# Heads, attention outputs and fourteen output-projection tiles turned by transposing DMAs instead of TensorE

### What does this kernel compute?

```python
h    = rmsnorm(x, g_mix)                             # x (8, 2048, 2048) f32
u, c_gate, b_gate, q, k, v, q_m = split(h @ w_in)    # 512 x3, 1024 x3, 512
y_conv = rmsnorm(b_gate * causal_conv3(c_gate * u), g_conv_out)
# 8 heads; q, k: two maps of 64 dims, QK-norm, partial rotary; v of 128 dims
a      = softmax(q1 k1^T) - lam * softmax(q2 k2^T)   # causal
y_diff = rmsnorm(a @ v, g_sub) * (1 - lam_init)
y_mem  = rmsnorm(cross_attention(q_m, rmsnorm(mem) @ w_mem_kv), g_mem_out)  # 4 heads, 256 keys
x  = x + concat([y_conv, y_diff, y_mem]) @ w_o
hf = rmsnorm(x, g_ffn)
return x + (silu(hf @ w_gate) * (hf @ w_up)) @ w_down     # hidden 5632
```

### What was edited?

The turns of the 80 head tiles (`qT`), of the 32 attention outputs (`yT`) and of the normed rows of tiles 0 to 13 (`fT`) become `dma_start_transpose` on SyncE's queue, from SBUF to SBUF. For heads and outputs the destination is that of the former VectorE copy, which goes. For the rows the gain stays a VectorE multiply, now in place on SBUF; tiles 8 to 13 share one buffer `turned`. Tiles 14 and 15 are still turned by TensorE. The conv scalings `cf` stand 6 us later in the list and the second load of rows 5.5 us later, T7 and T4 are summed beside tile 10 instead of 9, and T1 and T3 after the last group of the last tile. Cut to its core:

```diff
--- before.py
+++ after.py
@@ -27,6 +27,7 @@
+DMA_ROWS = 14
...
@@ -173,21 +175,12 @@
             self.put("hnv", n, b, q, prev)
             self.give(b, "tmp", n)
 
-        def turned():
-            b2, was2 = self.take()
-            self.pe(4 * T128, "qT", n, b2, was2, q)
-
-            def copied():
-                self.put("QTc", n, b2)
-                self.give(b2, "QT", n)
-
-            self.later(0.3, copied)
-
         self.put("hn0", n, b, q, prev)
         self.later(1.3, gained)
         self.later(3.3, lambda: self.put("hn2", n, q))
         self.later(5.3, lambda: self.put("hn3", n, q, prev))
-        self.later(7.6, turned, True)
+        self.slot_of[n] = q
+        self.later(6.4, lambda: self.put("QTc", n, q))
 
     def tile(self, hp, t, uqk, uv):
         n = 16 * hp + t
@@ -316,10 +309,10 @@
                             self.later(1.0, lambda: self.put("cr", tg))
                             for i in range(4):
                                 self.later(1.1, lambda i=i: self.put("cl", 4 * tg + i))
-                                self.later(6.0 + 0.9 * i, lambda i=i: self.put("cf", 4 * tg + i))
+                                self.later(12.0 + 0.9 * i, lambda i=i: self.put("cf", 4 * tg + i))
                             if tg == 3:
                                 self.later(1.2, lambda: self.put("rl", 0))
-                                self.later(10.0, lambda: self.put("rl", 1))
+                                self.later(15.5, lambda: self.put("rl", 1))
 
                     self.later(0.4, summed)
 
@@ -346,13 +339,17 @@
                 self.give(b, "ob", (t, cg))
                 if n == 3:
                     self.later(0.9, lambda: self.put("on", t))
-                    if t < NT - 1:
+                    if t < DMA_ROWS:
+                        self.later(6.0, lambda: self.put("fT", t))
+                        for g in range(2):
+                            self.later(17.5 + 0.2 * g, lambda g=g: self.put("fTc", t, g, None))
+                    elif t < NT - 1:
                         for g in range(2):
                             self.later(6.6 + 0.2 * g, lambda g=g: turned(g), True)
 
             def turned(g):
                 b, was = self.take()
-                self.pe(8 * T128, "fT", t, g, b, was)
+                self.pe(8 * T128, "fP", t, g, b, was)
 
                 def copied():
                     self.put("fTc", t, g, b)
@@ -485,20 +482,18 @@
             return
 
         def turned():
-            b, was = self.take()
-            self.pe(4 * T128, "yT", h, gp, b, was)
-
-            def copied():
-                self.put("yc", h, gp, b)
-                self.give(b, "yc", (h, gp))
-                if h == 7:
-                    self.turned_to = gp + 1
-
-            self.later(0.4, copied)
+            self.put("yT", h, gp)
+            if h < 6:
+                self.later(6.0, lambda: self.put("yS", h, gp))
+            elif h == 7:
+                self.later(6.0, lambda: landed(gp + 1))
+
+        def landed(n):
+            self.turned_to = n
 
         self.later(4.6, lambda: self.put("en", hp, hh, gp))
         self.later(6.6, lambda: self.put("ev", hp, hh, gp))
-        self.later(9.2, turned, True)
+        self.later(8.0, turned)
 
     def whole(self):
         for blk, ui in ((6, 0), (7, 1), (8, 2)):
@@ -749,6 +745,9 @@
         steps, before, last_of = plan.steps, plan.before, plan.last_of
         NST = len(steps)
         unit_step = {(d[1], d[2]): j for j, d in enumerate(steps) if d[0] == "m"}
+
+        def landed(n):
+            return of("QT%d" % plan.slot_of[n], n)
 
         def tsl(t):
             return slice(t * 128, (t + 1) * 128)
@@ -832,12 +831,6 @@
                         ins = pe.matmul(bank(bk, 256), lhsT=hT[:, kc, tsl(n % 16)], rhs=w[:, kc, :], start=(kc == 0), stop=(kc == 15))
                     if k0 == 8:
                         ins.then_inc(*up("vp", n))
-                elif kind == "qT":
-                    n, bk, was, q = a
-                    pe.wait_ge(*of("qb", n))
-                    if was:
-                        pe.wait_ge(*of(*was))
-                    turn(qbs[q], bk, 4).then_inc(*up("qT", n))
                 elif kind == "scores":
                     for b in sorted(a[0]):
...
@@ -858,7 +852,8 @@
                         continue
                     _, hp, hh, g, s = steps[j]
                     if s == 0:
-                        pe.wait_ge(*of("QT", 16 * hp + 2 * g + 1))
+                        pe.wait_ge(*landed(16 * hp + 2 * g))
+                        pe.wait_ge(*landed(16 * hp + 2 * g + 1))
                     QKT = QKTs[hp % 2]
                     for kk in range(2):
                         q0 = 128 if (s == g and kk == 1) else 0
@@ -897,11 +892,6 @@
                                 ins = pe.matmul(bank(4 + qt, 129, m * 129), lhsT=pt[:, c0:c0 + 128], rhs=Vx[:, kt, hh, :],
                                                 start=(kt == 0 and m == 0), stop=(kt == 2 * g + qt and m == 1), skip_group_check=True)
                     ins.then_inc(*up("pv", j))
-                elif kind == "yT":
-                    h, gp, bk, was = a
-                    pe.wait_ge(*of("y", (h, gp)))
-                    pe.wait_ge(*of(*was))
-                    turn(ysb[gp % 2], bk, 4).then_inc(*up("yT", (h, gp)))
                 elif kind == "cp":
                     j, tg, part, k0, bk, was, ui = a
                     if k0 == 0:
@@ -964,8 +954,8 @@
                             pe.wait_ge(*of("mx0_%d" % (t // 4)))
                             pe.wait_ge(*of("mx1_%d" % (t // 4)))
                             pe.wait_ge(*of("cf", t + 3))
-                            pe.wait_ge(*of("yc", (6, t // 4)))
-                            pe.wait_ge(*of("yc", (7, t // 4)))
+                            pe.wait_ge(*of("yT%d" % (t // 4 % 2), (6, t // 4)))
+                            pe.wait_ge(*of("yT%d" % (t // 4 % 2), (7, t // 4)))
                         pe.wait_ge(*of(*was))
                     w = WO[24 + cg if k0 < 8 else 28 + cg]
...
@@ -1192,7 +1182,7 @@
                     elif t == 9:
                         act.wait_ge(*of("y", (7, 3)))
                     if t > 1:
-                        act.wait_ge(*of("fT", (t - 2, 1)))
+                        act.wait_ge(*of("fT%d" % (t % 2), t - 2))
                     act.activation(out=normed(t), in_=rows[t % 2], func=AF.Square, accum_out=stx[t % 2][:, 0:1]).then_inc(*up("a_own"))
                     act.wait_ge(*now("a_own"))
                     rsqrt(stx[t % 2][:, 1:2], stx[t % 2][:, 0:1], float(D), "fr", t)
@@ -1275,12 +1265,13 @@
                 dve.tensor_tensor(out=dst, in0=a, in1=b, op=op).then_inc(*up(name, key))
 
             def scaled(t, g, bk, name, key):
-                if t == 8:
-                    dve.wait_ge(*of("fT", (7, 1)))
-                elif t > 8:
+                dst = hT[:, 8 * g:8 * g + 8, tsl(t)] if t < 8 else turned2[g]
+                if t < DMA_ROWS:
+                    dve.wait_ge(*of("fT%d" % (t % 2), t))
+                else:
                     dve.wait_ge(*of("h2s%d" % g, t - 1))
-                dve.wait_ge(*of("fT", (t, g)))
-                dve.tensor_tensor(out=hT[:, 8 * g:8 * g + 8, tsl(t)] if t < 8 else turned2[g], in0=bankb(bk).rearrange("p (k t) -> p k t", k=8),
+                    dve.wait_ge(*of("fT", (t, g)))
+                dve.tensor_tensor(out=dst, in0=dst if t < DMA_ROWS else bankb(bk).rearrange("p (k t) -> p k t", k=8),
                                   in1=c_gffn[:, 8 * g:8 * g + 8].unsqueeze(2).to_broadcast([128, 8, 128]), op=ALU.mult).then_inc(*up(name, key))
 
             def weight_sum(kb, name):
@@ -1342,22 +1333,9 @@
                     else:
                         dve.wait_ge(*of("tmp", n))
                     if prev is not None:
-                        dve.wait_ge(*of("qT", prev))
+                        dve.wait_ge(*landed(prev))
                     dve.tensor_tensor(out=groups(qbs[q], ng), in0=groups(tmps[q], ng),
                                       in1=st8s[q][:, 8:8 + ng].unsqueeze(2).to_broadcast([128, ng, nd]), op=ALU.mult).then_inc(*up("qb", n))
-                elif kind == "QTc":
-                    n, bk = a
-                    hp, t = n // 16, n % 16
-                    dve.wait_ge(*of("qT", n))
-                    if hp in (2, 3) and t == 0:
-                        dve.wait_ge(*of("sc", last_of[hp - 2]))
-                    if hp == 4:
-                        if t % 4 == 0:
-                            dve.wait_ge(*of("sc", unit_step[t // 4 - 2, 7]) if t > 4 else of("mv", (1, 1)))
-                        dst = QmT[:, t // 4 % 2, :, tsl(t % 4)]
-                    else:
-                        dst = QKTs[hp % 2][:, :, tsl(t)]
-                    dve.tensor_copy(dst, bankb(bk)[:, 0:512].rearrange("p (j t) -> p j t", j=4)).then_inc(*up("QT", n))
                 elif kind == "ones":
                     dve.wait_ge(*of("xb", NT - 1))
```

(72 more changed lines are left out.)

### What did one profiled run look like?

How to read it: one execution, slowest core, us unless ns; L and a number is a source line. 1 busy time by engine, 2 the same in 40 slices (tenths; PEclk the granted TensorE clock), 3 DMA queues, 4 the chain that set the end, 5 groups by cost and what they waited for, 6 DMA issues and landing times.

```text
span 2925.8 us, 46547 instructions; the slowest of 8 cores (2912.0 to 2925.8 us)
## 1 busy us (share of the span) xinstructions
PE 2813.0 (96%) x16564; PEld 1385.2 (47%) x16564; DVE 1432.5 (49%) x2604; ACT 701.5 (24%) x1207; POOL 266.5 (9%) x482
## 2 busy tenths in 40 slices
PE   3999999999999899999999999999999999999999
PEld 2655555545544444444444444444444444444444
DVE  4855565444555334466666661200466666650000
ACT  3555556445444321111111110000011111100000
POOL 2421112111100011100000000000000000000000
PEclk9999999999999899999999999999999999999999
DMA  7443032310343464444444447666544444455664
GB/s 183 130 86 55 12 57 47 51 27 5 55 84 95 126 178 163 147 81 86 87 87 87 87 87 166 137 135 131 110 86 86 87 86 87 87 116 96 132 130 119
DMA packets 84847, 284.79 MB, mean 97 GB/s; under 512 B 23696, under 2 KB 38032, under 8 KB 57744
## 3 DMA queue, kind: packets, MB, share of 16 engines
q0 software_dynamic: 24192, 171.98, 34.7%
q1 hardware_dynamic: 60432, 109.83, 11.1%
HBM read 408.66 MB, written 45.09 MB: 155 GB/s over the span
## 4 chain that ended last, share of the span: by engine, by line
PE 89%; DVE 4%; issue 2%; ACT 2%; DMA 1%; DVEq 0%; POOL 0%; SPq 0%; ACTq 0%; POOLq 0%
PE ps L1034 37%; PE ps L1055 21%; PE ps L973 7%; PE ps L821 7%; PE ps L913 5%; PE ps L897 5%; PE ps L868 3%; PE ps L832 3%; PE ps L791 2%; DMA arena<-pos 1%; DVE arena L1346 1%; ACT arena L1074 1%; DVE arena L1397 0%; ACT arena L1114 0%; DVE arena L1371 0%
## 5 line engine op out<-in xcount | busy, mean ns | idle before, releaser
L1034 PE MATMUL ps<-arena 128*128 128x512 bf16 x4928 | 1073.3, 379 | 8.9 <-ACT arena L1212 4.4
L1034 PEld LDWEIGHTS ps<-arena 128*128 128x128 bf16 x4928 | 479.5, 98 | 602.1 <-issue 32.4
L1055 PE MATMUL ps<-arena 128*128 128x512 bf16 x2816 | 608.1, 379 | 0.0
L1275 DVE TENSOR_TENSOR arena<-arena,ps 128x512 f32<-128x512 f32 x528 | 362.1, 686 | 348.0 <-PE ps L1034 316.8
L1055 PEld LDWEIGHTS ps<-arena 128*128 128x128 bf16 x2816 | 275.6, 98 | 332.2
L1275 DVE TENSOR_TENSOR arena<-arena 128x1024 bf16<-128x1024 bf16 (+2 forms) x538 | 361.8, 720 | 68.7 <-DMA arena<-wgu 63.7
L1114 ACT ACTIVATE arena<-ps 128x1024 bf16<-128x1024 f32 (+1 forms) x288 | 281.1, 976 | 323.9 <-PE ps L868 323.5
L1275 DVE TENSOR_TENSOR arena<-ps,arena 128x512 bf16<-128x512 f32 (+1 forms) x152 | 104.3, 686 | 484.9 <-PE ps L1055 483.0
L821 PE MATMUL ps<-arena 128*128 128x512 bf16 x1280 | 308.5, 381 | 0.0
L1212 ACT ACTIVATE arena<-ps 128x512 f32<-128x512 f32 x88 | 52.2, 594 | 802.5 <-PE ps L1034 802.5
L973 PE MATMUL ps<-arena 128*128 128x512 bf16 x1024 | 229.3, 381 | 0.0
(11 more groups left out here) (115 smaller groups left out, 1517.8 us busy)
## 6 DMA issues: line engine op xcount, KB each, us to landing
arena<-wgu POOLq DMA_DIRECT2D x88, 1024.0 KB, 9.6
arena<-wd POOLq DMA_DIRECT2D x40, 1024.0 KB, 10.1
arena<-x SPq DMA_DIRECT2D x32, 1024.0 KB, 6.1
arena<-wmix POOLq DMA_DIRECT2D x32, 1024.0 KB, 14.7
run<-arena SPq DMA_DIRECT2D x16, 1024.0 KB, 3.9
arena<-run SPq DMA_DIRECT2D x64, 256.0 KB, 12.0
out<-arena SPq DMA_DIRECT2D x64, 256.0 KB, 14.1
mix<-arena SPq DMA_DIRECT2D x40, 128.0 KB, 1.9
```

What stands on the lines that cost most here:

```text
L1034: ins = pe.matmul(bank(b0 + bk), lhsT=lhs[:, kc, :], rhs=rhs[:, kc, :], start=(first and kc == 0), stop=(last and kc == 7), skip_group_che ...
L1055: ins = pe.matmul(bank(i), lhsT=places[ch][:, tsl(i)], rhs=w[:, c, :], start=(ch == 0), stop=(ch == NHC - 1))
L1275: dve.tensor_tensor(out=dst, in0=a, in1=b, op=op).then_inc(*up(name, key))
```

### What were the times without the change?

| | us |
|---|---|
| median of 3 runs | 2923.5 |
| lowest, highest | 2919.02, 3165.97 |
| the profiled execution's own time | 2927.36 |
| its span on the slowest core (core 0) | 2925.8 |
| spans of the other cores | 2912.0 to 2918.5 |
| TensorE's mean granted clock, by core | 0.994 to 0.999 |
| VectorE busy | 1432.5 (49%) |
| ScalarE busy | 701.5 (24%) |
| GpSimd busy | 266.5 (9%) |
| DMA, mean over the span | 97 GB/s |

### Faster or slower?

The edit saved 0.75% of the run time.

The changed kernel takes 0.9925 of the time of the kernel before, with a 95% interval of 0.9902 to 0.9948: 22 us of 2,923.5. The lowest of 14 runs is 2,897.8 us against 2,919.0 us.

A forecast was written before the change was run, and what follows sets the result against it. TensorE, busy for 96% of the span, was taken as the limit. From 2,923.5 us, 53 us of turns and 15 us of waits came off and 7 us were added: likeliest 2,862 us, 8 in 10 between 2,838 and 2,905.

The forecast's parts named there:

- the price of the 672 turns: TensorE's queue: 672 of 992 turning matmuls leave, priced by busy time at 0.079 us each, 53 us gained.
- That TensorE is the limit and that what leaves its queue is worth its own time: First 1,250 us: TensorE, busy 96% of the span, gains the time of whatever leaves, unless a new wait replaces it.
- 15 us from VectorE's waits: TensorE's waits for VectorE, masks and normed heads, and VectorE's for conv rows: 15 of 47 us taken as gain.
- Heads are made long before their scores, so this hides: Head tiles: transposing transfers on SyncE's queue, estimated at 3 to 4 us each, would be hidden before the scores.
- The estimate of 3 to 4 us for a head: Transposing transfer of one head on SyncE's queue: 3 to 4 us, estimated from landing times of plain transfers.
- The 7 us charged to the output projection: Output projection, tiles 8 to 13 sharing one buffer: tight, VectorE can stand for a late transfer, 7 us lost.
- The estimate of 6 to 9 us for a tile of 512 KB: Transposing transfer of one tile's rows in the output projection: 6 to 9 us, against 14.3 us of TensorE per tile.

### Why was the prediction wrong?

The kernel became 22 us faster (0.9925, 0.9902 to 0.9948), not 61. What it gained comes from the turns that left TensorE, worth 38 us. The largest cause of the shortfall is that VectorE, in order, stood for one of only two slots of the normed heads while the transposing transfer that reads it was held up beside weight loads. With three to four slots instead, and the rest of the change kept, the kernel took 0.9867 (0.9844 to 0.9889) of the time before, 17 us less than the change. On the two cores read closely, 10 to 13 us of it lie after the x stage (the first 145 to 160 us, in which the rows of x are normed and turned), where the first memory heads are made beside a weight load. The second cause is of nearly the same size: the price of the 672 turns was 15 us too high.

- **That TensorE is the limit and that what leaves its queue is worth its own time** was right. 38 us of turns left it, and with 8.6 us of waits that went with them that is 46.6 us. With more slots core 1 gained 46.0 us (2,912.4 to 2,866.4), and the slowest core 39 us.
- **"The 992 were busy for 78.7 us, 0.079 us each, so 672 are 53 us"** failed as a size. From start to start four turns take 0.22 us and sixteen 0.90 us, 0.056 each, so 672 are 38 us. Doubling those turns in the kernel before cost 31 us (22 to 40 by the interval). The term was 15 us too large, since a group's busy time counts the tail that its follower overlaps; in groups of four the tail is nearly half. On core 1 the turns' own row lost 55.9 us and TensorE's whole busy time 35.9 us. The Trainium skill, "Perfetto Trace Analysis", section "Identifying the Most-Contended Engine", says that the busy share of matmuls is not a good measure of how close a kernel is to its roofline, because pipelined instructions look smaller in the trace. Here busy time misleads too, but the other way round: a group of four turns is busy for 0.39 us and takes 0.22.
- **15 us from VectorE's waits** was too much. The 8.6 us before a turn of a head went. 6.5 of them were in the x stage, which ended 14.4 us sooner on core 1: 64 turns at 0.056 are 3.6 us, those waits 6.5, and some 4 us are left without a row. The waits for masks hardly changed. On core 0, where the prediction read them, they fell from 38.4 to 34.1 us with the single wait of 9.0 us; on core 1, which had no wait above 2.5 us, they rose from 31.0 to 34.6. VectorE got free of 33.5 us of copies, but that did not shorten them. New waits took the place of the old: all of TensorE's idle time on core 1 fell from 106.6 to 105.5 us.
- **"Heads are made long before their scores, so this hides"** was the step that failed in kind. No wait of the scores for a transfer shows. But the transfer does not hide from the writer of its source: the next head but one must be normed into the same slot. On cores 0, 3 and 4 VectorE stood 14 to 16 us at once for that, and TensorE 12 to 14 us behind it. On all eight cores it stood again at the first memory heads, 8.6 to 13.9 us, and TensorE 5.4 to 10.7 us for that. The estimate of 3 to 4 us for a head was right for a free moment (the median is 2.4 us) and far too low beside weight loads: 28.2 us at worst on core 0, 17.1 us at the first memory heads of core 1. Moving the two weight loads of the x stage from tiles 8 and 10 to 2 and 4 moved the stand on core 0 from 113-129 us to 79-92 us and left the time at 0.992.
- **The same step left out what the transfers do to others.** With more slots the x stage of core 0 still ended at 158.2 us (160.4 in the change, 143.7 on core 1 with more slots), because there the x tiles land late. With the heads alone put back on TensorE the x tiles beside the weight loads landed in a median of 7.7 us on core 0, against 18.9 us in the change, and the kernel took 0.9940, within the noise of the whole change. So 320 turns and 8 us of waits were earned by the heads' transfers and given back on the slowest core. What is left after the slots, some 7 us between the 46.6 us and the measured 39, fits these late x tiles; no run took them away.
- **The 7 us charged to the output projection** was too much, within what the runs resolve. The estimate of 6 to 9 us for a tile of 512 KB was right (a median of 7.5 us on core 1), and the one buffer of tiles 8 to 13 never paced TensorE. VectorE stood 15.7 us on core 1 and 22.5 us on core 0 for rows of x, but TensorE waited only 2.6 to 7 us at the start of the feed-forward part, where it had waited 4.4 us before. After the last value step core 1 gained 12.4 us, and the 224 turns of this part are 12.5. With the heads back on TensorE the other 352 turns, 20 us at 0.056, brought 17.5 us (12 to 23 by the interval).
- **Not in the prediction at all: the clock and the slowest core.** After the long stands of TensorE came stretches at the lower level (1.2 GHz): on core 0 the granted clock was 0.50 from 129 to 134 us. Core 3's mean granted clock went from 0.998 to 0.992; 0.006 of 2,900 us is 17 us of full clock, part of it while TensorE stood anyway. The time is that of the slowest of eight cores, so a stand that some cores escape still counts in full. Core 1 gained 37.0 us and core 3 17.3.

The ledger of core 1: 38 us of turns and 8.6 us of waits for normed heads off; 5.2 us more at the turns of the memory outputs (1.5 to 6.7), 3.2 us at a value projection, 3.6 us at masks on. That is 35 us of the 37.0 measured; smaller waits and the lower clock after the stand (0.93 from 371 to 400 us) are not in it.

### What carries over to other kernels?

Price removed TensorE work from start to start in the timeline, or by doubling it, and not by the busy time of its group, most of all where it stands in groups of four short matmuls. When a copy moves from an engine to a DMA, look at who next writes its source, and give that buffer enough slots for the latest landing, beside the largest transfers of the other queues, rather than for the median. Look also at what else those queues carry: more slots took away the waits for the slot, but not the late x tiles. And read such a change on all cores: where a kernel's time is the slowest of eight, a stand that only some have is paid in full.

### What did the runs show of the hardware?

A transposing transfer of 128 KB lands in nearly the time of a plain store (medians of 2.4 and 2.0 us). The Trainium skill, "Advanced Engine Details and Errata", section "X-Bar Transpose (TRN2)", says that transposing DMAs on this chip are as fast as regular ones; where the DMA engines are free, the trace nearly agrees.

Beside weight loads of GpSimd's queue a head's transfer took 14 to 28 us in the x stage of core 0 and 8 to 13 us in that of core 1. The traffic of core 0's engines was 113 to 127 GB/s from 110 to 134 us, after 198 from 100 to 110, while their packets' time was 0.76 to 1.61 of these stretches. With the heads turned by TensorE, the same weight loads and x tiles landed in medians of 11.8 and 7.7 us there instead of 19.6 and 18.9. On one core of a neighbouring pair this delay was mostly absent. The Trainium skill, "DMA: Bandwidth & Descriptors", section "Queues, rings and completion order", says that each engine takes turns between the queues at whole packets. That two queues share the engines is seen in these windows; turns taken evenly would not by themselves explain the fall in traffic, and no run here settles what does, nor why only one core of a pair is hit.

The in-place gain of a turned row, from SBUF with a broadcast second operand, takes VectorE 1,496 ns for 128x1024; the same from a PSUM bank took 1,217 ns in the kernel before. Leaving PSUM made that step slower, not faster.
